# First loads in pieces, a last norm shared with GpSimd, a later wait for V, and products behind a norm in two stages

### What does this kernel compute?

```python
# per layer
proj = x @ w_in                      # columns for conv, retention q k v and gate, memory q, merge gates
a_out = (cb * conv3(cc * ch)) @ w_conv_out
b_out = (silu(rg) * groupnorm(retention(rotary(q), rotary(k), v))) @ w_ret_out
m_out = mem_attention(mq, mem_k, mem_v) @ w_mem_out
merged = g0 * a_out + g1 * b_out + g2 * m_out
x = layer_norm(alpha * x + merged @ w_out)          # norm 0
x = layer_norm(alpha * x + relu(x @ w_up) ** 2 @ w_down)   # norm 1
```

### Which lines change?

- The first four weight tiles are loaded in eight pieces (two k rows of two tiles each), ScalarE makes their high parts and GpSimd only their low parts; TensorE waits for each piece. The input x is loaded in pairs of k rows, half 0 by ScalarE's queue and half 1 by SyncE's behind the weight pieces; the table is loaded in two parts, the rotary part first. SyncE's loops over loads are unrolled.
- `four_a` and `four_b` take k 0 to 3 on all four tiles, then k 4 to 7; in `four_b` the second stage goes by pairs of k over the four tiles.
- Behind three of the norms VectorE takes half 0 ahead of the sums of half 1, in another order.
- In the last norm GpSimd subtracts the mean for k 3 to 7 of half 1, and VectorE scales.
- TensorE's wait for V comes behind the first scores and one gate tile.

```diff
--- before.py
+++ after.py
@@ -55,6 +55,7 @@
 GT = GRP * TS
 KV_RING = 5
 SHIFT_TILES = 2
+LAST_BY_POOL = 3
 RING = 4
 PIECE = KT * P
 
@@ -247,7 +248,11 @@
     side_free = [sem(f"side_free{i}") for i in range(4)]
     dve_step = sem("dve_step")
     table_in, vec_in, hist_in, mem_in = (sem(n) for n in ("table_in", "vec_in", "hist_in", "mem_in"))
-    x_in = [[sem(f"x_in{h}_{k}") for k in range(KT)] for h in range(2)]
+    x_in = [[sem(f"x_in{h}_{p}") for p in range(KT // 2)] for h in range(2)]
+    rope_in = sem("rope_in")
+    first_in = [sem(f"first_in{q}") for q in range(KT)]
+    first_hi, first_split = sem("first_hi"), sem("first_split")
+    last_mean_in, last_centred = sem("last_mean_in"), sem("last_centred")
     s_in_full = [sem(f"s_in_full{i}") for i in range(STATE_RING)]
     s_out_done = [sem(f"s_out_done{i}") for i in range(STATE_RING)]
     values_done = sem("values_done")
@@ -318,29 +323,44 @@
             for i in range(2):
                 load(l, t + 2 * i, i, w[bass.ds(l, 1), rows, bass.ds(col + i * 2 * P, 2 * P)])
 
-        with sp.Fori(0, DEPTH) as l:
-            with sp.Fori(0, 6) as j:
+        def x_pair(h, p):
+            rows = slice(2 * p * P, (2 * p + 2) * P)
+            return dict(out=r[:, 2 * p:2 * p + 2, COLS[h]], in_=xT[rows, COLS[h]].rearrange("(k p) c -> p k c", p=P))
+
+        for q in range(KT):
+            rows = slice(q % 4 * 2 * P, (q % 4 + 1) * 2 * P)
+            src = w_in[0:1, rows, C_RQ + q // 4 * 2 * P:C_RQ + (q // 4 + 1) * 2 * P]
+            sp.dma_start(stage[:, q // 4, q % 4 * 2:q % 4 * 2 + 2, :],
+                         src.rearrange("l (k p) c -> p (l k) c", p=P)).then_inc(first_in[q], 16)
+        for p in range(KT // 2):
+            sp.dma_start(**x_pair(1, p)).then_inc(x_in[1][p], 16)
+        sp.dma_start(table_sb[:, 0:K_DMP], table[:, 0:K_DMP]).then_inc(rope_in, 16)
+        four(0, 4 + T_RQK, w_in, 512 + C_RQ)
+        sp.dma_start(table_sb[:, K_DMP:K_ALL], table[:, K_DMP:K_ALL]).then_inc(table_in, 16)
+
+        for l in range(DEPTH):
+            for j in range(2 if l == 0 else 0, 6):
                 four(l, j * 4 + T_RQK, w_in, j * 512 + C_RQ)
...
@@ -390,10 +410,25 @@
             with pool.Fori(0, (TILES - T_WO) // RING + 1 - last) as it:
                 split_four(l, it * RING + T_WO)
 
-        split_four(0, 0)
+        for q in range(KT):
+            pool.wait_ge(first_hi, q + 1)
+            for k in (q % 4 * 2, q % 4 * 2 + 1):
+                hi, lo = (w[:, q // 4 * 2:q // 4 * 2 + 2, k * P:(k + 1) * P] for w in (w_hi, w_lo))
+                ins = nc.gpsimd.tensor_tensor(lo, stage[:, q // 4, k, :].rearrange("p (s c) -> p s c", s=2),
+                                              hi.bitcast(F32), ALU.subtract)
+            ins.then_inc(first_split, 1)
+            if q % 4 == 3:
+                pool.wait_ge(first_split, q + 1)
+                pool.sem_inc(stage_full[q // 4], 16)
+                pool.sem_inc(hi_done, 2)
+                pool.sem_inc(split_done, 2)
         with pool.Fori(0, DEPTH - 1) as l:
             layer(l, False)
         layer(DEPTH - 1, True)
+        pool.wait_ge(last_mean_in, 1)
+        for k in range(LAST_BY_POOL, KT):
+            nc.gpsimd.tensor_tensor(r[:, k, COLS[1]], r[:, k, COLS[1]], racc[:, COLS[1]],
+                                    ALU.subtract).then_inc(last_centred, 1)
 
 
     @block.tensor
@@ -447,33 +482,53 @@
 
         def four_a(l, t, ks_between):
 
+            if l == 0 and t == T_RQK:
+                for two in range(2):
+                    pe.wait_ge(pair_free[two], 1)
+                    for k in range(KT):
+                        pe.wait_ge(first_split, 4 * two + k // 2 + 1)
+                        pe.wait_ge(x_ready[0], k + 1)
+                        for j in (2 * two, 2 * two + 1):
+                            last = half_rows(j, 0, *X, [k])
+                            if k == KT - 1:
+                                last.then_inc(half_done, 1)
+                return
             for j in range(2):
                 may_start_a(l, t, j)
-            for k in range(KT):
+            for k in range(KT // 2):
                 pe.wait_ge(x_ready[0], x_count(l, t) + k + 1)
                 for j in range(2):
+                    half_rows(j, 0, *X, [k])
+            for j in (2, 3):
+                may_start_a(l, t, j)
+                half_rows(j, 0, *X, range(KT // 2))
+            for k in range(KT // 2, KT):
+                pe.wait_ge(x_ready[0], x_count(l, t) + k + 1)
+                for j in range(4):
                     last = half_rows(j, 0, *X, [k])
                     if k == KT - 1:
                         last.then_inc(half_done, 1)
-                if k == KT // 2 - 1:
+                if k == KT // 2:
                     ks_between()
-            for j in (2, 3):
-                may_start_a(l, t, j)
-                half_rows(j, 0, *X, range(KT)).then_inc(half_done, 1)
 
         def four_b(l, t, bank_free):
 
-            for j in range(2):
-                pe.wait_ge(bank_free, l * 4 + j + 1)
-            for k in range(KT):
+            for k in range(KT // 2):
                 pe.wait_ge(x_ready[1], x_count(l, t) + k + 1)
                 for j in range(2):
-                    last = half_rows(j, 1, *X, [k])
-                    if k == KT - 1:
-                        last.then_inc(tile_done, 1)
+                    if k == 0:
+                        pe.wait_ge(bank_free, l * 4 + j + 1)
+                    half_rows(j, 1, *X, [k])
             for j in (2, 3):
                 pe.wait_ge(bank_free, l * 4 + j + 1)
-                half_rows(j, 1, *X, range(KT)).then_inc(tile_done, 1)
+                half_rows(j, 1, *X, range(KT // 2))
+            for ks in ((4, 5), (6, 7)):
+                for j in range(4):
+                    for k in ks:
+                        pe.wait_ge(x_ready[1], x_count(l, t) + k + 1)
+                        last = half_rows(j, 1, *X, [k])
+                        if k == KT - 1:
+                            last.then_inc(tile_done, 1)
 
         def x_count(l, t):
             return l * 16 + (8 if t >= T_FF else 0)
@@ -673,10 +728,10 @@
 
             pe.wait_ge(table_in, 16)
             pe.wait_ge(rot_done, l * 8 + 8 + 2)
+            scores(0)
+            swish(0, 0)
             pe.wait_ge(v_ready, l * 4 + 4)
             pe.wait_ge(pair_free[1], l * (TILES // 2) + T_RG // 2 + 1)
-            scores(0)
-            swish(0, 0)
             outputs(0)
             swish(0, 1)
             scores(1)
@@ -924,10 +979,16 @@
     @block.scalar
     def _(act):
         act_fn = nc.scalar.activation
-        for h in range(2):
-            for k in range(KT):
-                act.dma_start(r[:, k, COLS[h]], xT[k * P:(k + 1) * P, COLS[h]]).then_inc(x_in[h][k], 16)
-        act.dma_start(table_sb[:, :], table).then_inc(table_in, 16)
+        for p in range(KT // 2):
+            rows = slice(2 * p * P, (2 * p + 2) * P)
+            act.dma_start(r[:, 2 * p:2 * p + 2, COLS[0]],
+                          xT[rows, COLS[0]].rearrange("(k p) c -> p k c", p=P)).then_inc(x_in[0][p], 16)
+        for q in range(KT):
+            act.wait_ge(first_in[q], 16)
+            hi = w_hi[:, q // 4 * 2:q // 4 * 2 + 2, q % 4 * 2 * P:(q % 4 + 1) * 2 * P]
+            act_fn(hi.rearrange("p s (k c) -> p k s c", k=2),
+                   stage[:, q // 4, q % 4 * 2:q % 4 * 2 + 2, :].rearrange("p k (s c) -> p k s c", s=2),
+                   ACT.Copy).then_inc(first_hi, 1)
 
         def free_pair(ins, i):
             ins.then_inc(pair_free[i % 2], 1)
@@ -1244,14 +1305,27 @@
                 high(0, 0)
                 square(1, 5)
                 high(0, 1)
-                square(1, 6)
+                if last:
+                    square(1, 6)
                 high(0, 2)
                 high(0, 3)
-                square(1, 7)
-                for k in range(4, KT):
-                    high(0, k)
+                if last:
+                    square(1, 7)
+                    high(0, 4)
+                    high(0, 5)
+                else:
+                    high(0, 4)
+                    square(1, 6)
+                    square(1, 7)
+                    high(0, 5)
+                    high(0, 6)
                 mean_square(1)
+                if last:
+                    act_fn(racc[:, COLS[1]], qb[:, 1, 0:HALF], ACT.Copy).then_inc(last_mean_in, 1)
                 root_of(1)
+                if last:
+                    high(0, 6)
+                high(0, 7)
                 start_next(0)
                 start_next(1)
                 for k in range(3):
@@ -1323,9 +1397,10 @@
         dve.sem_inc(hid_ready, 2)
         for h in range(2):
             for k in range(KT):
-                dve.wait_ge(x_in[h][k], 16)
+                if k % 2 == 0:
+                    dve.wait_ge(x_in[h][k // 2], 16)
                 split(x_hi[:, k, COLS[h]], x_lo[:, k, COLS[h]], r[:, k, COLS[h]]).then_inc(x_ready[h], 1)
```

(68 more changed lines are left out.)

### What did one profiled run look like?

How to read it: one execution, slowest core, us unless ns; L and a number is a source line. 1 busy time by engine, 2 the same in 40 slices (tenths; PEclk the granted TensorE clock), 3 DMA queues, 4 the chain that set the end, 5 groups by cost and what they waited for, 6 DMA issues and landing times.

```text
span 2215.2 us, 39775 instructions
## 1 busy us (share of the span) xinstructions
PE 2163.4 (98%) x16404; PEld 2117.6 (96%) x16404; DVE 965.8 (44%) x1458; ACT 351.4 (16%) x604; POOL 1383.7 (62%) x1604
## 2 busy tenths in 40 slices
PE   6999999999999999999999999999999999999997
PEld 6998999999998999999989989999999989999996
DVE  6246400533278522324692562006424793324147
ACT  2121111031013100000141210200410221000002
POOL 5754558645684866767666446676456757767672
PEclk9999999999999999999999999999999999999998
DMA  5323424234221222222123153242352212222321
GB/s 167 114 68 126 141 81 148 67 106 162 87 96 58 96 81 91 76 84 87 58 78 107 56 172 115 96 133 66 110 168 93 79 58 96 81 92 76 95 77 44
DMA packets 199794, 214.97 MB, mean 97 GB/s; under 512 B 5232, under 2 KB 192624, under 8 KB 199536
## 3 DMA queue, kind: packets, MB, share of 16 engines
q1 hardware_dynamic: 168832, 170.14, 24.3%
q10 hardware_dynamic: 30832, 42.90, 5.8%
HBM read 199.06 MB, written 13.97 MB: 96 GB/s over the span
## 4 chain that ended last, share of the span: by engine, by line
PE 93%; DVE 5%; POOL 1%; issue 1%; DMA 0%; ACT 0%; ACTq 0%; SPq 0%; POOLq 0%; DVEq 0%
PE gp L414 65%; PE gp L440 7%; PE gp L430 7%; PE qb L509 6%; PE gp L572 4%; PE qb L540 1%; POOL w_lo L376 1%; PE gp L758 1%; PE gp L567 1%; DVE r L1700 1%; DVE r L1794 1%; PE gp L746 1%; DVE r L1703 1%; DVE dacc L1656 0%; DVE qb L1697 0%
## 5 line engine op out<-in xcount | busy, mean ns | idle before, releaser
L376 POOL TENSOR_TENSOR w_lo<-stage,w_hi 128x256 fp32r<-128x256 f32 x1280 | 1046.3, 848 | 58.4 <-ACT w_hi L1078 31.7
L373 POOL TENSOR_SCALAR w_hi<-stage 128x1024 fp32r<-128x1024 f32 (+1 forms) x320 | 339.8, 1062 | 733.5 <-PE gp L414 434.0
L414 PE MATMUL gp<-x_hi,w_hi 128*128 128x288 f32 x2176 | 466.8, 296 | 0.0
L414 PE MATMUL gp<-x_hi,w_lo 128*128 128x288 f32 x2176 | 464.2, 295 | 0.0
L414 PE MATMUL gp<-x_lo,w_hi 128*128 128x288 f32 x2176 | 463.9, 295 | 0.0
L414 PEld LDWEIGHTS gp<-x_hi,w_hi 128*128 128x128 f32 x2176 | 349.6, 188 | 2.9 <-issue 2.6
L414 PEld LDWEIGHTS gp<-x_lo,w_hi 128*128 128x128 f32 x2176 | 349.4, 188 | 0.0
L414 PEld LDWEIGHTS gp<-x_hi,w_lo 128*128 128x128 f32 x2176 | 349.4, 188 | 0.0
L414 PE MATMUL gp<-b_hi,w_hi 128*128 128x288 f32 x1408 | 303.0, 297 | 0.0
L414 PE MATMUL gp<-b_hi,w_lo 128*128 128x288 f32 x1408 | 300.1, 295 | 0.0
L414 PE MATMUL gp<-b_lo,w_hi 128*128 128x288 f32 x1408 | 299.8, 294 | 0.0
(11 more groups left out here) (233 smaller groups left out, 3124.1 us busy)
## 6 DMA issues: line engine op xcount, KB each, us to landing
stage<-in_w_in SPq DMA_DIRECT2D x64, 1024.0 KB, 5.6
stage<-in_w_up SPq DMA_DIRECT2D x32, 1024.0 KB, 5.4
stage<-in_w_down SPq DMA_DIRECT2D x32, 1024.0 KB, 5.0
stage<-in_w_ret_out SPq DMA_DIRECT2D x8, 1024.0 KB, 5.1
stage<-in_w_mem_kv SPq DMA_DIRECT2D x8, 1024.0 KB, 5.1
stage<-in_w_out SPq DMA_DIRECT2D x8, 1024.0 KB, 5.1
s_in_c<-in_ret_state ACTq DMA_DIRECT2D x8, 512.0 KB, 5.3
out_ret_sample<-s_in_c ACTq DMA_DIRECT2D x8, 512.0 KB, 3.4
```

What stands on the lines that cost most here:

```text
L373: nc.gpsimd.tensor_scalar(hi, raw, 1.0, 1.0, ALU.mult, ALU.mult).then_inc(hi_done, 1)
L376: ins = nc.gpsimd.tensor_tensor(lo[:, k:k + 2, :], raw[:, k:k + 2, :], hi[:, k:k + 2, :].bitcast(F32), ALU.subtract)
L414: last = mm(gp[:, 2 * (i % 2) + half, 0:HALF], w[:, i % 4, k * P:(k + 1) * P], x(k, half), start=(n == 0), stop=(n == 3 * nk - 1))
```

### How fast was the old version?

| | |
|---|---|
| time, median of 3 | 2218.26 us |
| profiled execution | 2216.98 us, span 2215.2 us |
| granted TensorE clock, mean | 0.992 |
| TensorE busy | 2163.4 us (98%) |
| GpSimd busy | 1383.7 us (62%) |
| VectorE busy | 965.8 us (44%) |
| ScalarE busy | 351.4 us (16%) |
| TensorE's share of the chain that ended last | 93% |

### Faster or slower?

The changed kernel took 2233.64 us (median of 13 runs, 2223.57 to 2235.34) where the kernel before took 2216.01 us in the same comparison (13 runs, 2206.86 to 2223.79). The profiled execution has a span of 2230.9 us against 2215.2, TensorE busy 2178.8 us against 2163.4, a mean granted clock of 0.991 against 0.992.

The account below looks back on a forecast made before the run. TensorE was taken to bound the kernel, time being won only where it stands still or runs at low clock. Start 8, norms 7.5, V 2 and last norm 1.5 sum to 19 us won: 2199 us, range 2190 to 2209.

Parts of the forecast that it names:

- The start: Before the first product: smaller weight pieces, with ScalarE making the high part, let TensorE begin near 8 us; 8 us won.
- The norms: Behind three norms: four tiles per k give TensorE twice the work per arriving row; 2.5 us net each, 7.5 us.
- The late release: End of a norm's second stage: four tiles counted done together leave GpSimd's next 4.3 us split partly open, about 2 us.
- The later wait for V: At TensorE's wait for V: other work covers the wait, 2 us won.
- The last norm shared with GpSimd: In the last norm: five subtractions go to GpSimd, three run ahead of the reciprocal; 1.5 us won with hand-overs.
- The way to the slower side: After start and norms: whole 4.3 us split open, low clock, start's gain eaten; near 2225 us; chance of slower 0.03.

### Why was the prediction wrong?

Forecast were 2199 us, faster; measured were 2233.64 us, slower than the 2216.01 us before. The cause is the order in which TensorE takes the four weight tiles behind a norm. With TensorE's old order put back and all else of the change kept, the kernel took 2198.80 us. In the new order TensorE waits for GpSimd's split of weights, which it hardly did before. With that split made lighter (GpSimd leaves out half of the low parts of the tiles behind the norms) the kernel with the new order took 2207.34 us, the one with the old order 2191.32 us. Lined up at the same matmuls at the start and around the three norms, the new order costs 23.5 us more than the old one with the full split and 8.8 us more with the light one: nearly 15 us go with the split, and what the other 8.8 us consist of stays open. Between the profiled executions of the changed kernel and the one before lie 15.7 us: 20.5 us lost at the norms, 12.8 us won elsewhere, and 8.0 us of a slower pace of the matmuls in one stage, whose cause is open too.

- **The start, 8 us forecast: right in mechanism, a little less in size.** TensorE began at 7.2 us in place of 18.6, and was 6.6 us ahead after eight tiles. With TensorE's old order behind it the lead was 8.9 us; the difference goes with a wait of 2.73 us for the split behind the first four tiles.
- **The norms, 7.5 us won forecast: this step failed.** They cost 20.5 us more (8.3, 6.1 and 6.1); 12.7 us of it are longer waits of TensorE. The forecast set twice the work per arriving row of x against the rows alone, and took the four weight tiles for ready when half 0 begins. They aren't: GpSimd splits a tile in 4.4 us, and the product ahead of the norm releases one every 3.2 us (24 matmuls at 133 ns), so tile 3, the last of the four, is ready only 8.4 us after half 0 begins. In the kernel before it came as late, 8.2 us, but TensorE took two tiles with eight k rows each ahead of the other two, and didn't wait for it; the new order asks for tile 3 some 5 us after the start, and stood still for 3.04 us. That delay went on: half 1's averages come behind it on TensorE, VectorE waited 5.35 us for them, and half 1's rows came late. Putting TensorE's order back in half 0 alone took the kernel from 2233.64 to 2221.55 us.
- **The late release, 2 us per norm forecast: seen, but sized too small and its sequel left out of the sum.** As all four tiles are released at the end of half 1, TensorE waited 2.6 to 2.8 us for the next split, once at the start and once behind each norm, 10.9 us in all. Around the wait at norm 0 of layer 0 the granted clock was 0.66 over 10 us, with 47 matmuls where full clock gives about 77 (62 in 8 us). The 3 us behind the wait ran at 0.50, at the other two norms at 0.52 and (2.7 us) 0.57; behind the wait at the start the 10 us ran at 1.00. So 6.6 of the 20.5 us lie behind the four tiles, most of it by this low clock. Putting TensorE's order back in half 1 alone took the kernel to 2210.11 us; by lining up the traces 15.8 us of that drop are this order's.
- **VectorE's order wasn't at fault.** It was the rival explanation: half 0's rows go ahead of half 1's sums, which could have made half 1 late by itself. With VectorE's and ScalarE's old order put back alone, the kernel was slower still, 2237.36 us.
- **The later wait for V, 2 us forecast: right.** The two waits, 2.2 us together, are gone. By the traces the stretch that holds one gave 1.3 us in layer 0 and 2.4 us in layer 1, where a wait of 0.6 us for the split went too.
- **The last norm shared with GpSimd, 1.5 us forecast: right in mechanism, 2.5 us measured.** GpSimd's five subtractions took 3.80 us beside VectorE's reciprocal, and eight scalings ended the row.
- **The way to the slower side** that was named (late release, low clock, the gain at the start eaten, about 2225 us) was about half of what happened, and slower had been given a chance of 0.03. The wait for tile 3 wasn't named. Of the gain at the start 6.6 us were left, and 4.4 and 4.0 us in two kernels with the same start and the same wait behind it (TensorE's order put back in half 0; VectorE's order put back).

VectorE suffers from the same split. While GpSimd split a tile, VectorE's sum of squares took 1.19 us; with the light split, beside no split, the same sum took 0.46 us. The Trainium skill ("SBUF — State Buffer", "Who interferes with whom") says that VectorE and GpSimd share one pair of ports to the buffer, which one instruction holds alone; these two durations agree with that, though they don't show how long one waits for the other. So a GpSimd that works on the split early in a norm costs twice: its own tile is late, and the sums beside it are slow. With TensorE's old order, where no tile behind a norm was waited for, the lighter split cut TensorE's waits for VectorE's sums from 13.5 to 6.9 us.

### What carries over to other kernels?

An order that gives the consumer more work per arriving row also asks for its other operand sooner. Before such a reordering, put the ready times of both operands on one line, and ask when the ring places come back: releasing all of them in the last microseconds leaves the producer's first 4.4 us partly open, however long it idled before. Where the producer (here GpSimd at 4.4 us a tile) is slower than the releases that feed it (3.2 us), the tile that is asked for last is the one to watch.

### What did the runs show of the hardware that wasn't expected?

At a granted clock of 1.00, the same product matmuls run at one of two paces through a whole stage of some 320 us. A window of the kernel before and one of the changed kernel, in the same stage (w_up and w_down of layer 1):

```profile
1900.00:1950.00 50.00, 50.00 (x387) 50.00 (x386) 25.50 (x25) 4.99 (x8) 39.94 (x41) 1.00 0.25 82
```

```profile
1910.00:1960.00 50.00, 50.00 (x377) 50.00 (x376) 25.07 (x24) 5.27 (x8) 38.61 (x39) 1.00 0.27 85
```

387 against 377 matmuls in 50 us, or 130 against 133 ns from one to the next, with no wait in either. In the kernel before this gave 8.0 us in layer 1 and nothing in layer 0, where it too ran at 377. That fits the clusters in which the times of one kernel lie: 2207, 2215 and 2223 us before, 2224 and 2233 us after. The profiled executions, with one quick stage and none, lie in the middle cluster of the one and the upper one of the other; of the other executions there is no trace.

The slower pace was nearly the rule where TensorE came into that stage from a wait for the split. In the four profiled kernels with such a wait (the whole change, TensorE's order put back in half 0 alone, VectorE's order put back, the new order with the light split) no such stage ran at 130 ns; of the four without it, three had one or two such stages. Three of the changed kernel's 13 runs lie in its quicker cluster, so such a wait doesn't seem to rule out the quicker pace. If the link holds, some of the difference of the medians is an indirect cost of the open split; what sets the pace was not isolated, and stays open. The 20.5 us that the norms cost hold none of these 8.0 us; about 1.3 us of them are the same pace, in the four tiles that follow behind two of the norms.
